# Dense SwiGLU with tokens stationary: rstd applied after the products, hidden rows transposed on TensorE, turns at both seams placed inside weight units

## What was changed

Gate and up of the dense layer now have the tokens stationary (128x128 of xT) and the weights moving (512 columns). `rstd` is applied by the silu activation and by the product of up and silu. The hidden tile then has tokens on its rows, so TensorE transposes it, eight 128x128 blocks a step, into the two PSUM banks that held the up result, and ScalarE and VectorE make its high and low part from there. The matmul with `diag` becomes a transpose of the unscaled x. Half 0 of the turn is put inside the unit before a seam, half 1 behind the first unit after it. The order of the first units of every mixer and of the dense layer is interleaved, so that two units need half 0 alone. The last down product is split: both units' first column half, then the second, with the turn between. The last two steps are taken out of the hardware loop's body.

```diff
         def turn_bank(j, b):
             if j == 3:
-                return b
+                return (2, 3, 4, 6)[b]
             return (6, 7, 4, 5)[b] if j % 3 == 1 else 4 + b
 
...
-        CHUNK_UNIT = (0, 2, 4, 7)
+        CHUNK_UNIT = ((0, 2), (1, 3), (4, 5), (7, 8))
         CHUNK_BANK = ((0, 1), (2, 3), (0, 1), (3, 2))
...
         def gate_unit(base, c, h, d=0):
-            return (base + h, d) if c == 0 else (base + 4 + h, d)
+            return (base + 2 * h, d) if c == 0 else (base + 4 + h, d)
 
         def up_unit(base, c, h, d=0):
-            return (base + 2 + h, d) if c == 0 else (base + 6 + h, d)
+            return (base + 1 + 2 * h, d) if c == 0 else (base + 6 + h, d)
 
...
             def mixer(l):
                 base = MIX[l]
                 ahead(base + 1)
-                turn_hi(3 * l, range(4))
+                if l:
+                    squares(2, 0, 4)
+                turn_hi(3 * l, range(2))
                 ahead(base + 2)
-                for n in range(2):
-                    squares(2 * l, n, 4 if l else None)
+                if l == 0:
+                    squares(0, 0)
+                squares(2 * l, 1, 4 if l else None)
                 ahead(base + 3)
+                turn_hi(3 * l, range(2, 4))
+
...
                 turn_hi(3 * l + 1, range(2, 4))
                 ahead(base + MIX_UNITS + 1)
                 squares(2 * l + 1, 0, 8 * l)
+                turn_hi(3 * l + 2, range(2))
                 if l == 0:
                     ahead(base + MIX_UNITS + 2)
-                    squares(1, 1, 0)
-                    turn_hi(2, range(4))
-                else:
-                    turn_hi(5, range(2))
-                    squares(3, 1, 8)
-                    turn_hi(5, range(2, 4))
+                squares(2 * l + 1, 1, 8 * l)
+                if l == 0:
+                    ahead(base + MIX_UNITS + 3)
+                turn_hi(3 * l + 2, range(2, 4))
 
             def silu_step(g, u):
 
                 act.wait_ge(s_used, no(u) + 1)
                 if not first_step(g):
                     act.wait_ge(s_hid, g)
-                act.activation(silu[:], ps[:, 0:2, :], ACT.Silu).then_inc(s_silu, 1)
-
-            def hidden_hi(g, prev_down):
-
-                act.wait_ge(s_hid, g + 1)
-                act.wait_ge(s_used, no(prev_down) + 1)
-                act.copy(hT_hi[:], hid[:]).then_inc(s_hhi, 1)
+                for t in range(T):
+                    last = act.activation(silu[:, t * CH:(t + 1) * CH], ps[:, t, :], ACT.Silu, scale=rstd[:, t:t + 1])
+                last.then_inc(s_silu, 1)
+
+            def hidden_hi(g, h_hi):
+
+                act.wait_ge(s_hT, g + 1)
+                act.copy(h_hi, ps[:, 2:4, :].rearrange("p b n -> p (b n)").rearrange("p (j s) -> p j s", j=4)
+                         ).then_inc(s_hhi, 1)
 
             def dense_swiglu(base):
 
-                for i in range(issued[0] - base, 4):
+                for i in range(issued[0] - base, 5):
                     split_hi(act, (base + i, 0))
+                act.wait_ge(s_rstd, 2)
                 silu_step(0, gate_unit(base, 0, 1, 0))
-                split_hi(act, (base + 4, 0))
                 split_hi(act, (base + 5, 0))
-                with act.Fori(1, STEPS) as c:
+                b = base + 4
+                with act.Fori(1, STEPS - 1) as c:
                     d = c - 1
-                    b = base + 4
                     split_hi(act, (b + 2, d))
                     split_hi(act, (b + 3, d))
+                    hidden_hi(d, hT_hi[:])
                     silu_step(c, gate_unit(base, 1, 1, d))
-                    hidden_hi(d, (b - 1, d))
                     for i in range(4, 8):
                         split_hi(act, (b + i, d))
+                d = STEPS - 2
+                split_hi(act, (b + 2, d))
+                split_hi(act, (b + 3, d))
+                hidden_hi(d, hT_hi[:])
+                silu_step(STEPS - 1, gate_unit(base, 1, 1, d))
+                for i in range(4, 7):
+                    split_hi(act, (b + i, d))
+                hidden_hi(STEPS - 1, hT_last[0])
+                split_hi(act, (b + 7, d))
 
             mixer(0)
             dense_swiglu(FFN[0])
-            hidden_hi(STEPS - 1, (FFN[0] + FFN_UNITS - 3, 0))
             issued[0] = FFN[0] + FFN_UNITS
-            ahead(FFN[0] + FFN_UNITS + 2)
             mixer(1)
 
 
...
                 turn_lo(3 * l + 1, range(2, 4))
                 for n in range(2):
-                    ahead(base + (MIX_UNITS if n == 0 else MIX_UNITS + 2 - l))
-                    if l == 1 and n == 1:
-                        turn_lo(5, range(2))
+                    ahead(base + MIX_UNITS + n)
+                    if n == 1:
+                        turn_lo(3 * l + 2, range(2))
                     dve.wait_ge(s_used, base + IN_UNITS + 3 + n)
                     add(2 * n, n)
                 if l == 0:
-                    dve.wait_ge(s_rstd, 2)
-                    for t in range(T):
-                        last = dve.tensor_scalar(diag[:, t, :], ident[:], rstd[:, t:t + 1], None, ALU.mult)
-                    last.then_inc(s_diag, 1)
-                    turn_lo(2, range(4))
-                else:
-                    turn_lo(5, range(2, 4))
+                    ahead(base + MIX_UNITS + 3)
+                turn_lo(3 * l + 2, range(2, 4))
 
             def hidden(g, u):
 
                 dve.wait_ge(s_used, no(u) + 1)
                 dve.wait_ge(s_silu, g + 1)
                 if not first_step(g):
-                    dve.wait_ge(s_hlo, g)
-                dve.tensor_tensor(hid[:], ps[:, 2:4, :], silu[:], ALU.mult).then_inc(s_hid, 1)
-
-            def hidden_lo(g):
+                    dve.wait_ge(s_hT, g)
+                for t in range(T):
+                    at = slice(t * CH, (t + 1) * CH)
+                    last = dve.scalar_tensor_tensor(hid[:, at], ps[:, 2 + t, :], rstd[:, t:t + 1], silu[:, at],
+                                                    ALU.mult, ALU.mult)
+                last.then_inc(s_hid, 1)
+
+            def hidden_lo(g, h_hi, h_lo):
                 dve.wait_ge(s_hhi, g + 1)
-                dve.tensor_tensor(hT_lo[:], hid[:], hT_hi[:].bitcast(F32), ALU.subtract).then_inc(s_hlo, 1)
+                turned = ps[:, 2:4, :].rearrange("p b n -> p (b n)").rearrange("p (j s) -> p j s", j=4)
+                dve.tensor_tensor(h_lo, turned, h_hi.bitcast(F32), ALU.subtract).then_inc(s_hlo, 1)
 
             def dense_swiglu(base):
                 for i in range(issued[0] - base, 6):
                     split_lo(dve, (base + i, 0))
+                dve.wait_ge(s_rstd, 2)
                 hidden(0, up_unit(base, 0, 1, 0))
-                with dve.Fori(1, STEPS) as c:
+                b = base + 4
+                with dve.Fori(1, STEPS - 1) as c:
                     d = c - 1
-                    b = base + 4
                     split_lo(dve, (b + 2, d))
                     split_lo(dve, (b + 3, d))
-                    hidden_lo(d)
+                    hidden_lo(d, hT_hi[:], hT_lo[:])
                     split_lo(dve, (b + 4, d))
                     split_lo(dve, (b + 5, d))
                     hidden(c, up_unit(base, 1, 1, d))
                     split_lo(dve, (b + 6, d))
                     split_lo(dve, (b + 7, d))
+                d = STEPS - 2
+                split_lo(dve, (b + 2, d))
+                split_lo(dve, (b + 3, d))
+                hidden_lo(d, hT_hi[:], hT_lo[:])
+                split_lo(dve, (b + 4, d))
+                split_lo(dve, (b + 5, d))
+                hidden(STEPS - 1, up_unit(base, 1, 1, d))
+                split_lo(dve, (b + 6, d))
+                hidden_lo(STEPS - 1, *hT_last)
+                split_lo(dve, (b + 7, d))
 
             mixer(0)
             dense_swiglu(FFN[0])
-            hidden_lo(STEPS - 1)
             issued[0] = FFN[0] + FFN_UNITS
-            ahead(FFN[0] + FFN_UNITS + 2)
+            ahead(FFN[0] + FFN_UNITS + 1)
             dve.wait_ge(s_y0, 1)
             add(4, 0, 2)
+            turn_lo(3, range(2))
             dve.wait_ge(s_used, FFN[0] + FFN_UNITS)
             add(5, 1, 2)
+            ahead(FFN[0] + FFN_UNITS + 3)
+            turn_lo(3, range(2, 4))
             mixer(1)
 
 
...
-                elif j == 2:
-                    pe.wait_ge(s_diag, 1)
                 elif j:
-                    pe.wait_ge(s_added, (4 if j == 3 else 8) + T * (half + 1))
+                    pe.wait_ge(s_added, {2: 0, 3: 4, 5: 8}[j] + T * (half + 1))
                 for k in range(4 * half, 4 * half + 4):
                     for t in range(T):
                         o = ps[:, turn_bank(j, k // 2), (k % 2) * S + t * P:(k % 2) * S + (t + 1) * P]
                         cols = slice(k * P, (k + 1) * P)
-                        if j == 2:
-
-                            mm = pe.matmul(o, x_sb[:, t, cols], diag[:, t, :], start=True, stop=True)
-                        else:
```

(169 more changed lines are left out.)

## What the kernel has to compute

```python
def rms_norm(x, w):
    var = jnp.mean(x * x, axis=-1, keepdims=True)
    return x * lax.rsqrt(var + NORM_EPS) * w

def swiglu(h, w_gate, w_up, w_down):
    return (jax.nn.silu(h @ w_gate) * (h @ w_up)) @ w_down

for l in range(2):
    h = rms_norm(x, attn_norm_w[l])
    x = x + hybrid_mixer(h, cos, sin, w_in[l], ...)      # attention + short convolution
    h = rms_norm(x, ffn_norm_w[l])
    x = x + (swiglu(h, dense_w_gate[0], dense_w_up[0], dense_w_down[0]) if l == 0
             else moe_swiglu(h, router_w[0], ...))       # 8 experts, top 2
return rms_norm(x, final_norm_w)
```

## Baseline

| what | before |
|---|---|
| median of three runs | 1493.47 us (1493.46 to 1496.82) |
| the profiled execution's own time | 1500.14 us |
| its span | 1498.4 us |
| TensorE busy over the span | 1447.3 us (97%) |
| VectorE / ScalarE busy over the span | 1142.2 us (76%) / 939.3 us (63%) |
| TensorE busy, 150 to 350 us (dense) | 200.00 us; DMA share 0.56 |
| cast of a unit, ScalarE (line 272) | 1.91 us |
| low part of a unit, VectorE (line 277) | 2.29 us |
| hidden tile: silu / product / high / low | 1.02 / 1.23 / 1.04 / 1.23 us |
| wait of TensorE for `hT_lo` at the last down unit | 2.45 us |
| starts of the seven matmuls behind it | about 0.43 us apart, later ones 0.233 us |

### Its profile

How to read it: one execution, slowest core, us unless ns; L and a number is a source line. 1 busy time by engine, 2 the same in 40 slices (tenths; PEclk the granted TensorE clock), 3 DMA queues, 4 the chain that set the end, 5 groups by cost and what they waited for, 6 DMA issues and landing times.

```text
span 1498.4 us, 20002 instructions
## 1 busy us (share of the span) xinstructions
PE 1447.3 (97%) x7234; PEld 1206.8 (81%) x7236; DVE 1142.2 (76%) x858; ACT 939.3 (63%) x830; POOL 19.5 (1%) x74
## 2 busy tenths in 40 slices
PE   6988999999998899999999999999999999999997
PEld 5868999997776688888888888888888888888885
DVE  5664544445566888898898898888889888888886
ACT  5544343333464677777777777777777777777774
POOL 2000000000000100000000000000000000000000
PEclk9999999999999899999999999999999999999998
DMA  9424555555532699999999999999999999999992
GB/s 346 167 62 145 189 194 173 193 177 162 174 126 85 214 374 366 367 345 376 349 341 358 367 358 356 363 334 353 368 365 341 379 346 342 365 369 353 348 368 96
DMA packets 184839, 429.18 MB, mean 286 GB/s; under 512 B 8096, under 2 KB 10192, under 8 KB 184784
## 3 DMA queue, kind: packets, MB, share of 16 engines
q1 hardware_dynamic: 182736, 425.77, 79.3%
q0 software_dynamic: 576, 2.62, 0.5%
q10 hardware_dynamic: 1472, 0.04, 0.1%
HBM read 427.36 MB, written 1.05 MB: 286 GB/s over the span
## 4 chain that ended last, share of the span: by engine, by line
PE 95%; DVE 2%; ACT 1%; DMA 1%; issue 0%; POOL 0%; SPq 0%; DVEq 0%; ACTq 0%; POOLq 0%
PE ps L1181 29%; PE ps L1183 29%; PE ps L1182 29%; PE ps L1394 2%; PE ps L1281 1%; DVE xT_lo L808 1%; DMA x_sb<-in_x 1%; ACT xT_hi L492 1%; PE ps L1491 0%; PE ps L1492 0%; DVE lo L277 0%; PE ps L1464 0%; PE ps L1465 0%; PE ps L1259 0%; PE ps L1205 0%
## 5 line engine op out<-in xcount | busy, mean ns | idle before, releaser
L277 DVE TENSOR_TENSOR lo<-raw,hi 128x2048 fp32r<-128x2048 f32 x404 | 920.2, 2290 | 258.3 <-ACT hi L272 257.3
L272 ACT CAST hi<-raw 128x2048 fp32r<-128x2048 f32 x404 | 772.6, 1914 | 340.8 <-PE ps L1183 338.5
L1181 PE MATMUL ps<-hi,xT_hi 128*128 128x512 f32 (+1 forms) x672 | 265.1, 395 | 11.0 <-DVE xT_lo L808 11.0
L1183 PE MATMUL ps<-hi,xT_lo 128*128 128x512 f32 (+1 forms) x672 | 261.4, 389 | 0.0
L1182 PE MATMUL ps<-lo,xT_hi 128*128 128x512 f32 (+1 forms) x672 | 261.0, 388 | 0.0
L1181 PE MATMUL ps<-hi,hT_hi 128*128 128x512 f32 x560 | 222.3, 397 | 4.2 <-DVE hT_lo L958 2.4
L1182 PE MATMUL ps<-lo,hT_hi 128*128 128x512 f32 x560 | 221.8, 396 | 0.0
L1183 PE MATMUL ps<-hi,hT_lo 128*128 128x512 f32 x560 | 221.7, 396 | 0.0
L1181 PE MATMUL ps<-hi,xU_hi 128*128 128x512 f32 x448 | 179.4, 400 | 0.0
L1182 PE MATMUL ps<-lo,xU_hi 128*128 128x512 f32 x448 | 176.9, 395 | 0.0
L1183 PE MATMUL ps<-hi,xU_lo 128*128 128x512 f32 x448 | 176.9, 395 | 0.0
(11 more groups left out here) (219 smaller groups left out, 1096.6 us busy)
## 6 DMA issues: line engine op xcount, KB each, us to landing
raw<-in_moe_w_gate SPq DMA_DIRECT2D x112, 1024.0 KB, 6.4
raw<-in_moe_w_up SPq DMA_DIRECT2D x112, 1024.0 KB, 7.0
raw<-in_moe_w_down SPq DMA_DIRECT2D x112, 1024.0 KB, 6.0
raw<-in_w_in SPq DMA_DIRECT2D x18, 1024.0 KB, 5.4
raw<-in_dense_w_gate SPq DMA_DIRECT2D x14, 1024.0 KB, 5.0
raw<-in_dense_w_up SPq DMA_DIRECT2D x14, 1024.0 KB, 5.0
raw<-in_dense_w_down SPq DMA_DIRECT2D x14, 1024.0 KB, 4.8
raw<-in_w_out SPq DMA_DIRECT2D x8, 1024.0 KB, 5.1
```

Source lines behind the costliest of these rows:

```text
L272: act.copy(hi[s % SPLIT][:], raw[s % RAW][:]).then_inc(s_hi, 1)
L277: dve.tensor_tensor(lo[s % SPLIT][:], raw[s % RAW][:], hi[s % SPLIT][:].bitcast(F32), ALU.subtract).then_inc(s_lo, 1)
L1181: pe.matmul(out_ap, a_hi, b_hi, start=start, stop=False, **kw)
L1183: return pe.matmul(out_ap, a_lo, b_hi, start=False, stop=stop, **kw)
```

## Timing with the edit

Faster: a run takes 0.65% less time than it did.

The changed kernel takes 1485.92 us (median of four runs, 1485.35 to 1486.38), against 1493.47 us before (1493.24 to 1496.82): a ratio of 0.9935, interval 0.9921 to 0.9949, 7.5 us less. The forecast was 1478 us with a range of 1473 to 1484; the direction held, the gain was half of the 15.5 us forecast, and the time lies 1.9 us above the range.

The account below looks back on a forecast made before the run. TensorE was taken to set the dense layer's time, so only its instruction stream and the two seams count. 2.1 + 8.8 + 1.8 + 3.8 - 1 = 15.5 us gained gave 1478 us, range 1473 to 1484.

Parts of the forecast that it names:

- the first seam: From the last mixer matmul to the first dense one: with turns inside units, 8.8 of 10.8 us go.
- the second seam: The way back from dense layer to second mixer, 3.8 us, loses 1.8 us.
- The products: Dense gate and up: half as many matmuls, twice as wide, save 0.3 us a unit, 8.4 us over 28 units.
- seven blocks of transposes: Dense layer: seven turns of the hidden tile, eight transposes each, cost about 0.9 us each, 6.3 us in all.
- The rival that the transposed tile would come late: Dense steps: ScalarE's PSUM copy-out queues behind a cast and split; six waits, 22 us lost, 1500 us; chance of slower 0.03.
- The last down unit: End of the dense layer: it no longer waits, 2.45 us gained.
- seven matmuls at half clock: Behind the last down unit's wait: seven matmuls at half clock, 1.4 us more gained.
- the split turn: First mixer: the kernel's first turn, split in two, puts about 1 us on the path.

## Review

### Why the forecast had the direction and half the gain

**The main cause of the gain is at the two seams, where TensorE no longer waits for turns.** With the seams' turns put back between the layers, and everything else of the change kept, the kernel took 1494.11 us against 1485.92 us: 8.2 us, more than the whole gain of 7.5. The forecast took 8.8 us for the first seam and 1.8 us for the second. In a trace of the kernel before at 1493.53 us the seams span 10.65 us (115.55 to 126.20) and 3.80 us (368.36 to 372.16), each less two blocks of eight transposes of 0.88 us and one normal start of 0.23 us: 8.7 and 1.8 us. Both terms were right. They hold two things: with the turns outside, but `rstd` applied behind the products, the first seam took 6.11 us, so about 4.5 us of its 8.7 are the diagonal that nothing waits for now, and the rest is the placing. At the second seam that run is 1.8 us worse than the kernel before (5.56 against 3.80 us), so its 8.2 us are not the placing alone.

The stages of the two kernels, by the starts of TensorE's matmuls, with each half turn that stands inside a unit (0.88 us) counted at its seam:

| stage | before, execution of 1493.53 us | after | difference |
|---|---|---|---|
| first mixer | 115.55 | 121.34 | +5.8 |
| first seam | 10.65 | 1.98 | -8.7 |
| dense layer | 242.16 | 236.98 | -5.2 |
| second seam | 3.80 | 1.99 | -1.8 |
| second mixer, to the first gather | 115.23 | 117.09 | +1.9 |
| first gather at | 487.39 | 479.38 | -8.0 |

So the seams gave 10.5 us and the dense layer 5.2, and the two mixers took 7.7 of it back.

**The products: right.** The forecast gave the wide form 0.3 us a unit, 8.4 us in all, and took 6.3 us back for seven blocks of transposes, 2.1 us net. With the narrow products back the kernel took 1493.54 us, 7.6 us more; a block of transposes costs 1.03 us less the 0.23 us of a normal start, and 0.08 us for the start behind it, 0.88 us, seven of them 6.2 us. That leaves 1.4 us. A steady step went from 34.22 to 33.90 us, which for seven steps is 2.2 us; the two figures differ by less than such runs do. The rival that the transposed tile would come late did not occur: no wait stands in the steady steps. The Trainium skill, "TensorE: Matmul & The Clock Gate", section "Wait — 56ns, not 53.3ns?", states a distance of N / 2.4 GHz plus about 2.5 ns at full clock; by it 512 columns take 215.7 ns. Here they took 227 ns, and twice 256 columns 240 ns, so the saving per pair, 13 ns, is five times the 2.5 ns of the page; the measurement decides.

**The last down unit: mechanism right, size off.** The forecast took 2.45 us of waiting and 1.4 us for seven matmuls at half clock behind it. The wait stood in both kinds of trace and is gone. The 1.4 us were in the trace at hand and not in the one of 1493.53 us, where the matmuls behind the same wait start 0.23 us apart from the second on.

**The step that failed: the first mixer, where the forecast put 1 us for the split turn and nothing for the new order of units.** By the table it is 5.8 us longer. The split turn costs 0.9 us of that, as forecast. A wait of TensorE that the kernel before did not have costs 2.2 us. Interleaved, the first chunk is complete after three units instead of two; its copy-out (1.27 us), the sine table's load (1.28 us) and the sines then stand on ScalarE directly ahead of the cast that the fifth unit needs. The remaining 2.7 us are clock: twelve matmuls 0.43 us apart at the start instead of seven, 1.0 us, and 3.4 us at half clock in the output stage, 1.7 us. Runs agree: with the first turn whole again the kernel took 1484.48 us, 1.4 us less; with the first four units in their old order as well 1481.06 us, 4.9 us less than the changed kernel, and the wait was gone. How much of those 4.9 us beyond the split turn and the wait belongs to the order stays open: that kernel's trace also had no slow matmul at the start.

**The second step that failed: the clock.** The forecast counted the lower level (1.2 GHz; matmuls of 512 columns 0.43 us apart instead of 0.23) only as a gain of 1.4 us, read in an execution of 1500.14 us and subtracted from the median, 1493.47 us, and put nothing for it in the mixers. The same program ran from 1492.06 to 1499.58 us on one chip, and the mean granted clock follows, from 0.994 to 0.987. In its first 500 us the traced execution had 30.8 us at the lower level, the one of 1493.53 us 13.7 us, and the changed kernel's trace 17.1 us. That trace has one stretch in each mixer's output stage that the 1493.53 us execution did not have; each costs 1.7 us, and the one in the second mixer is nearly all of the 1.9 us there. Both begin within a microsecond behind a wait of 2.28 us for the turned tile's low part, which stands in the kernel before too. Whether the change brings these stretches is not shown: the traces of the changed kernel and of its four variants all have at least one in each mixer, of the four traces of the kernel before three have one in the first mixer and two in the second. The Trainium skill, "TensorE: Matmul & The Clock Gate", section "What's actually happening", says that the number of matmuls at the lower clock varies from run to run, because the monitor's phase is independent of the kernel's start; seven to ten slow matmuls at the start of the unchanged kernel, in its four traces, fit that.

**The spans' difference of 14.6 us, near the forecast's 15.5, is luck.** It sets a trace with 30.8 us at half clock against one with 17.1 us. Against the execution of 1493.53 us, with 13.7 us, the changed kernel gains 8.0 us of span (1491.8 to 1483.8), near the 7.5 us of the medians. From the forecast to that figure: 15.5 us, less 1.4 for the seven matmuls, 2.2 for the wait, 2.7 for the clock in the first mixer and 1.9 in the second, make 7.3 us; the dense layer came out 0.6 us better than its two terms of 2.1 and 2.45 us. That is an account of two traces; the medians have 1 us or so of such clock in them.

### What to carry to other kernels

Read the profiled execution's own time beside the median before taking terms from its rows: if it is longer, find the rows at the lower clock and leave out what they cost, or take a second trace. Compare two traces only if their time at the lower clock is alike. When a turn is split so that its second half hides inside work, price the new order of units too: follow each in-order engine through the first units and see whether a copy-out or a table load now stands ahead of the cast that the next unit needs. The two seams gave 10.5 us here, by taking `rstd` off the path and by moving dependent transposes inside units; turning the operands around gave only about 2 by itself, since the transposes it needs took back most of what the wider matmuls gave, but it is what lets `rstd` be applied late.

### What the runs showed of the hardware that was not expected

The same program on the same chip gave times from 1492.06 to 1499.58 us, many of them near 1493.5 and 1496.2 us, and the stretches at half clock came and went at the same few places: behind the transposes of the mixer's output stage, behind the last down unit's wait of 2.45 us, at the seam. A wait of the same 2.45 us was followed by seven matmuls 0.43 us apart in one execution and by none in another. The recorded clock can read 1.00 where the distances say half clock: in the first matmuls of seven of the nine traces. A wait that the profile names "issue" was a wait for VectorE: the matmul started 0.1 us after the first of two operations shown in one row had ended.
